# Adding the experts' gated rows to x2 in DRAM with an accumulating indirect store, in place of a table of two rows per token

### What does this kernel compute?

```python
x = x + concat([y_pool, y_conv]) @ w_out + b_out          # called x2 in the kernel
hm = rms_norm(x, norm2_g)
# the best group of four, then the two best experts of its eight; p_grp is the group's probability
gates = p_grp * (top_p / jnp.sum(top_p, axis=-1, keepdims=True))
# tokens sorted by expert and padded to blocks of 128 rows
def expert(xblk, e):
    return (jax.nn.silu(xblk @ w_eg[e]) * (xblk @ w_eu[e])) @ w_ed[e]      # w_eg, w_eu 1024x512, w_ed 512x1024
y = jnp.zeros((N + 1, D)).at[buf_tok].add(yb * buf_gate[:, None])
x = x + y[:N]
out = rms_norm(x, norm_f_g)
```

### Which lines change?

The block's rows are scaled by their gates when ScalarE copies them out of PSUM, and the indirect store adds them to x2 in DRAM (`compute_op=ALU.add`). For this the gates are written to a small table in DRAM once, and for each block a second indirect DMA gathers the 128 gates of its rows (4 bytes each), by s_idx; the store goes by g_idx. Rows of hm and x2 lie in DRAM with token (tile t, row p) at row p*9+t, padded to 1152 rows; the 64 spare rows of the last tile are filled by two small loads. The table y2, its 18 loads, the 18 combines, and the ordering of a token's two experts (swap) are gone. The nine loads of x2, which went out as buffers came free at the loop's end, go out after the last store has landed.

```diff
+        gate_dram = nc.dram_tensor("gate_scratch", [2 * NROWS, 1], F32).ap()
+        hm_tiles = hm_dram.rearrange("(p t) d -> t p d", t=NT)
+        x2_tiles = x2_dram.rearrange("(p t) d -> t p d", t=NT)
...
+            for tiles in (hm_tiles, x2_tiles):
+                sp.dma_start(tiles[NT - 1][ROWS[NT - 1]:P, :], x_sample[0, 0:P - ROWS[NT - 1], :]).then_inc(spare_in, 16)
...
-                sp.dma_start(x2_dram[t * P:t * P + ROWS[t], :], xt[t % 2][0:ROWS[t], :]).then_inc(x2_out[t % 2], 16)
+                sp.dma_start(x2_tiles[t][0:ROWS[t], :], xt[t % 2][0:ROWS[t], :]).then_inc(x2_out[t % 2], 16)
...
-            for t in range(NT):
-                if t == NT - 1:
-                    sp.wait_ge(ix_done, 2)
-                elif t % 2 == 0:
-                    sp.wait_ge(low_done, upto(rest, 2 + t // 2 - RING))
-                sp.dma_start(x_in[t][0:ROWS[t], :], x2_dram[t * P:t * P + ROWS[t], :]).then_inc(f_x[t], 16)
             sp.dma_start(gf_bc, norm_f_g.partition_broadcast(P)).then_inc(gf_in, 16)
-            sp.wait_ge(scat, 32 * rest + 32)
-            for t in range(NT):
-                load_y2(0, t)
+            sp.wait_ge(ix_done, 2)
+            sp.wait_ge(low_done, upto(rest, 1))
             sp.wait_ge(sc_all, 1)
             for t in range(NT):
-                load_y2(1, t)
+                sp.dma_start(x_in[t][0:ROWS[t], :], x2_tiles[t][0:ROWS[t], :]).then_inc(f_x[t], 16)
...
-            def result(blk, down_used):
+            def result(blk, b, down_used):
                 act.wait_ge(piece_used, down_used)
                 act.wait_ge(scat, 16 * blk + 16)
-                act.activation(ye, ye_ps, ACT.Copy).then_inc(ye_done, 1)
+                act.wait_ge(gate_in, 16 * blk + 16)
+                act.activation(ye, ye_ps, ACT.Copy, scale=slot_gate[b][:, 0:1]).then_inc(ye_done, 1)
...
-            for t in range(NT):
-                combine(0, t)
-            for t in range(NT):
-                combine(1, t)
-                if t == 0:
-                    dve.wait_ge(gf_in, 16)
-                else:
-                    final(t - 1)
-            final(NT - 1)
+            dve.wait_ge(gf_in, 16)
+            for t in range(NT):
+                final(t)
...
             def scatter(at, rows=ye):
-                pool.indirect_dma_start(out=y2_dram,
+                pool.indirect_dma_start(out=x2_dram,
                                         out_offset=bass.IndirectOffsetOnAxis(ap=at, axis=0),
                                         in_=rows, in_offset=None,
-                                        bounds_check=last_row, oob_is_err=False).then_inc(scat, 16)
+                                        bounds_check=last_row, oob_is_err=False,
+                                        compute_op=ALU.add).then_inc(scat, 16)
...
+            def gate_rows(blk, b, copies):
+
+                pool.tensor_copy(cur[:, 2:3], s_idx[:, bass.ds(blk, 1)]).then_inc(cur_done, 1)
+                pool.wait_ge(cur_done, copies)
+                pool.sem_inc(cur_seen, 1)
+                pool.indirect_dma_start(out=slot_gate[b][:, :], out_offset=None, in_=gate_dram,
+                                        in_offset=bass.IndirectOffsetOnAxis(ap=cur[:, 2:3], axis=0),
+                                        bounds_check=last_gate, oob_is_err=False).then_inc(gate_in, 16)
...
+            pool.wait_ge(gates_done, 1)
+            pool.dma_start(gate_dram.rearrange("(p n) o -> p (n o)", p=P),
+                           gates_m.rearrange("p t k -> p (t k)")).then_inc(gate_out, 16)
+            pool.wait_ge(gate_out, 16)
+
             def body(i, overflow):
                 for b in (0, 1):
-                    next_rows(2 * i + b + 3, 4 * i + 1 + 2 * b)
-                    store_rows(2 * i + b, 4 * i + 2 + 2 * b)
+                    next_rows(2 * i + b + 3, 6 * i + 1 + 3 * b)
+                    gate_rows(2 * i + b, b, 6 * i + 2 + 3 * b)
+                    store_rows(2 * i + b, 6 * i + 3 + 3 * b)
 
             rest = pair_loop(pool, body)
-            store_rows(2 * rest, 4 * rest + 1)
-            store_rows(2 * rest + 1, 4 * rest + 2)
+            for b in (0, 1):
+                gate_rows(2 * rest + b, b, 6 * rest + 1 + 2 * b)
+                store_rows(2 * rest + b, 6 * rest + 2 + 2 * b)
```

More of the change, by code:

```diff
@@ L73, in sem @@
             return ctx.enter_context(nc.semaphore(name))
-        hm_dram = nc.dram_tensor("hm_scratch", [T, D], F32).ap()
-        x2_dram = nc.dram_tensor("x2_scratch", [T, D], F32).ap()
-        y2_dram = nc.dram_tensor("y2_scratch", [2 * T, D], F32).ap()
+        NROWS = P * NT
+        hm_dram = nc.dram_tensor("hm_scratch", [NROWS, D], F32).ap()
+        x2_dram = nc.dram_tensor("x2_scratch", [NROWS, D], F32).ap()
+        gate_dram = nc.dram_tensor("gate_scratch", [2 * NROWS, 1], F32).ap()
+        hm_tiles = hm_dram.rearrange("(p t) d -> t p d", t=NT)
+        x2_tiles = x2_dram.rearrange("(p t) d -> t p d", t=NT)
         SZ_BIG = 2 * KD * T
@@ L137, in trunk_kernel @@
         prod_t = r_s2[:, D + 2 * NT * E:D + 2 * NT * E + 2 * E].rearrange("p (k e) -> p k e", e=E)
-        assert 2 * T < 4096 and NT == KD + 1 and 2 * KD * (T - D) >= KD * P and SEQ == KD * P
+        assert 2 * NROWS < 4096 and NT == KD + 1 and 2 * KD * (T - D) >= KD * P and SEQ == KD * P
         hots = ([big[:, 2 * KD * D + i * P:2 * KD * D + (i + 1) * P] for i in range(KD)] +
@@ L165, in trunk_kernel @@
             place("x_last", AT_HTR, D)[:, :]]
-        y_at = [[AT_BIG + (2 + t // 2) * HP + (t % 2) * D for t in range(NT - 1)] + [AT_ARENA + LOW_AT[1] * HP],
-                [AT_BIG + (0, 1, 6, 7)[t // 2] * HP + (t % 2) * D for t in range(NT - 1)] + [AT_ARENA + LOW_AT[1] * HP + D]]
-        y_in = [[place(f"y_in{k}_{t}", y_at[k][t], D)[:, :] for t in range(NT)] for k in range(2)]
         junk_f = arena[:, LOW_AT[0] * HP:LOW_AT[0] * HP + D]
@@ L205, in trunk_kernel @@
         edif = sb("edif", [P, NT])
-        gates = sb("gates", [P, 2, NT])
+        gates_m = sb("gates", [P, NT, 2])
+        gates = gates_m.rearrange("p t k -> p k t")
+        slot_gate = [sb("slot_gate0", [P, 1]), sb("slot_gate1", [P, 1])]
         gtmp = sb("gtmp", [P, 2, NT])
-        swap = sb("swap", [P, NT])
-        rowv = sb("rowv", [P, 2 * NT])
         pref = sb("pref", [P, NT + 1, E])
@@ L222, in trunk_kernel @@
         g_idx = sb("g_idx", [P, NBLK + 2], U32)
-        cur = sb("cur", [P, 2], U32)
+        cur = sb("cur", [P, 3], U32)
         warm = sb("warm", [P, 1])
@@ L281, in trunk_kernel @@
         f_x = [sem(f"f_x{t}") for t in range(NT)]
-        f_in = [[sem(f"f_in{k}_{t}") for t in range(NT)] for k in range(2)]
-        gf_in, f_acc, f_sum, f_sd, f_rs, f_y = map(sem, ("gf_in", "f_acc", "f_sum", "f_sd", "f_rs", "f_y"))
+        gf_in, f_sum, f_sd, f_rs, f_y = map(sem, ("gf_in", "f_sum", "f_sd", "f_rs", "f_y"))
+        gates_done, gate_out, gate_in, spare_in = map(sem, ("gates_done", "gate_out", "gate_in", "spare_in"))
         f_out = sem("f_out")
@@ L459, in _ @@
                 sp.wait_ge(x2_done, t + 1)
-                sp.dma_start(x2_dram[t * P:t * P + ROWS[t], :], xt[t % 2][0:ROWS[t], :]).then_inc(x2_out[t % 2], 16)
+                sp.dma_start(x2_tiles[t][0:ROWS[t], :], xt[t % 2][0:ROWS[t], :]).then_inc(x2_out[t % 2], 16)
                 sp.wait_ge(hm_done, t + 1)
-                sp.dma_start(hm_dram[t * P:t * P + ROWS[t], :], hm[t % 2][0:ROWS[t], :]).then_inc(hm_out[t % 2], 16)
+                sp.dma_start(hm_tiles[t][0:ROWS[t], :], hm[t % 2][0:ROWS[t], :]).then_inc(hm_out[t % 2], 16)
                 if t + 2 < NT:
@@ L481, in _ @@
                 sp.dma_start(raw[n], src[:, half * HP:(half + 1) * HP]).then_inc(raw_in[n], 16)
-            for s in range(2):
-                sp.wait_ge(x2_out[s], 16 * len(range(s, NT, 2)))
-            for t in range(NT):
-                if t == NT - 1:
-                    sp.wait_ge(ix_done, 2)
-                elif t % 2 == 0:
-                    sp.wait_ge(low_done, upto(rest, 2 + t // 2 - RING))
-                sp.dma_start(x_in[t][0:ROWS[t], :], x2_dram[t * P:t * P + ROWS[t], :]).then_inc(f_x[t], 16)
-            sp.dma_start(gf_bc, norm_f_g.partition_broadcast(P)).then_inc(gf_in, 16)
-            def load_y2(k, t):
-                src = y2_dram[2 * t * P:2 * (t * P + ROWS[t]), :].rearrange("(p k) n -> p k n", k=2)[:, k, :]
-                sp.dma_start(y_in[k][t][0:ROWS[t], :], src).then_inc(f_in[k][t], 16)
-            sp.wait_ge(scat, 32 * rest + 32)
-            for t in range(NT):
-                load_y2(0, t)
+            sp.dma_start(gf_bc, norm_f_g.partition_broadcast(P)).then_inc(gf_in, 16)
+            sp.wait_ge(ix_done, 2)
+            sp.wait_ge(low_done, upto(rest, 1))
             sp.wait_ge(sc_all, 1)
             for t in range(NT):
-                load_y2(1, t)
+                sp.dma_start(x_in[t][0:ROWS[t], :], x2_tiles[t][0:ROWS[t], :]).then_inc(f_x[t], 16)
             for t in range(NT):
@@ L770, in body @@
                         high(i, at + n)
```

(48 more changed lines are left out.)

### What does the profiler show before the change?

The page is one execution under the profiler, slowest core; times in us unless marked ns, Lnnn a source line. Parts: engine busy times, 40 slices in busy tenths (PEclk is TensorE's granted clock), DMA queues, the critical chain, the costliest instruction groups (busy, mean ns, idle before and its releaser), DMA issues.

```text
span 1068.4 us, 13431 instructions
## 1 busy us (share of the span) xinstructions
PE 945.7 (89%) x4446; PEld 774.7 (73%) x4446; DVE 865.0 (81%) x967; ACT 635.7 (59%) x623; POOL 293.1 (27%) x324
## 2 busy tenths in 40 slices
PE   4999999896898783969999999999999999999920
PEld 3888888574687563758888888888888888888720
DVE  6289998969756646889889898989898989898658
ACT  7244453563531103648787878787878787878515
POOL 2178688375153101002121212121212121212010
PEclk8999999897998875879999999999999999999965
DMA  8221111121351142579999999999999999999877
GB/s 265 82 61 40 40 40 45 37 104 45 133 217 60 69 153 90 214 262 368 379 377 390 389 391 383 402 384 384 384 392 372 384 384 374 380 385 384 296 248 273
DMA packets 67531, 268.63 MB, mean 251 GB/s; under 512 B 15359, under 2 KB 28159, under 8 KB 42921
## 3 DMA queue, kind: packets, MB, share of 16 engines
q1 hardware_dynamic: 57993, 250.36, 63.0%
q0 software_dynamic: 9504, 17.85, 4.4%
HBM read 254.09 MB, written 30.86 MB: 267 GB/s over the span
## 4 chain that ended last, share of the span: by engine, by line
PE 84%; DVE 6%; ACT 3%; DMA 3%; issue 3%; POOL 1%; SPq 0%; DVEq 0%; POOLq 0%; ACTq 0%
PE ps L1076 11%; PE ps L1074 11%; PE ps L1075 11%; PE ps L925 8%; PE ps L1088 6%; PE ps L1090 6%; PE ps L1089 6%; PE ps L801 5%; PE ps L802 5%; PE ps L803 5%; PE ps L1063 3%; PE ps L980 2%; PE ps L1095 1%; PE ps L839 1%; DMA arena<-hm_scratch,g_idx 1%
## 5 line engine op out<-in xcount | busy, mean ns | idle before, releaser
L726 ACT ACTIVATE big<-arena 128x2048 fp32r<-128x2048 f32 x192 | 362.5, 1913 | 70.4 <-PE ps L1090 38.6
L1525 DVE TENSOR_TENSOR low<-arena,big 128x2048 fp32r<-128x2048 f32 x126 | 285.2, 2285 | 39.8 <-ACT big L726 39.8
L1074 PE MATMUL ps<-big,ring 128*128 128x512 f32 x512 | 204.4, 399 | 2.4 <-DVE ring L1530 2.4
L1076 PE MATMUL ps<-big,ring 128*128 128x512 f32 x512 | 202.4, 395 | 0.0
L1525 DVE TENSOR_TENSOR big<-arena,big 128x2048 fp32r<-128x2048 f32 x66 | 151.0, 2289 | 16.5 <-ACT big L726 16.2
L1208 DVE SCALAR_TENSOR_TENSOR ps<-arena,cols,ps 128x512 f32<-128x512 f32 (+1 forms) x174 | 137.2, 788 | 6.0
L925 PE MATMUL ps<-big,ring 128*128 128x512 f32 (+1 forms) x432 | 113.4, 423 | 14.0 <-DVE ring L1274 7.1
L1074 PEld LDWEIGHTS ps<-big,ring 128*128 128x128 f32 x512 | 96.9, 189 | 22.1 <-DVE ring L1530 2.8
L925 PEld LDWEIGHTS ps<-big,ring 128*128 128x128 f32 (+1 forms) x432 | 84.6, 199 | 38.6 <-DVE ring L1274 7.5
L1076 PEld LDWEIGHTS ps<-big,ring 128*128 128x128 f32 x512 | 96.9, 189 | 21.2
L1088 PE MATMUL ps<-big,hT 128*128 128x512 f32 x256 | 103.0, 402 | 10.1 <-DVE hT L1540 10.1
(11 more groups left out here) (240 smaller groups left out, 1394.7 us busy)
## 6 DMA issues: line engine op xcount, KB each, us to landing
arena<-in_w_eg SPq DMA_DIRECT2D x64, 1024.0 KB, 7.5
arena<-in_w_eu SPq DMA_DIRECT2D x64, 1024.0 KB, 7.2
arena<-in_w_ed SPq DMA_DIRECT2D x64, 1024.0 KB, 7.6
arena<-in_x_prompt SPq DMA_DIRECT2D x16, 512.0 KB, 4.5
y_in<-y_scratch SPq DMA_DIRECT2D x16, 512.0 KB, 7.8
arena<-in_w_in SPq DMA_DIRECT2D x12, 512.0 KB, 3.6
arena<-in_w_out SPq DMA_DIRECT2D x8, 512.0 KB, 3.9
x_scratch<-arena SPq DMA_DIRECT2D x8, 512.0 KB, 2.6
```

The costliest lines, as they stand in the source:

```text
L726: act.activation(we_h[n % RING], raw[n % RING], ACT.Copy).then_inc(high_done, 1)
L1074: pe.matmul(out, part_h[b][:, k, :], wh[:, q, :], start=(k == 0), stop=False)
L1076: ins = pe.matmul(out, part_l[b][:, k, :], wh[:, q, :], start=False, stop=(k == KD - 1))
L1525: dve.tensor_tensor(we_l[n % RING], raw[n % RING], we_h[n % RING].bitcast(F32), ALU.subtract).then_inc(low_done, 1)
```

### How long did it take before?

| | |
|---|---|
| time, median of 3 runs | 1068.87 us (1068.7 to 1072.86) |
| profiled execution, its time | 1070.19 us |
| its span | 1068.4 us, mean granted clock 0.925 |
| busy | PE 945.7 us (89%), DVE 865.0 (81%), ACT 635.7 (59%), POOL 293.1 (27%) |
| chain that ended last | PE 84%, DVE 6%, ACT 3%, DMA 3%, issue 3% |
| queue of SyncE's loads and stores | 57993 packets, 250.36 MB, 63.0% of 16 engines |
| queue of GpSimd's indirect DMA | 9504 packets, 17.85 MB, 4.4% |

### What happened to the run time?

Slower: a run takes 0.53% more time than it did.

The changed kernel takes 1076.75 us (median of 10 runs, 1073.14 to 1081.36) against 1070.65 us for the kernel before in the same rounds (10 runs, 1067.37 to 1077.67): ratio 1.0053, 95% interval 1.003 to 1.0077. It is half a per cent slower, where some 7 us less (1062 us) had been forecast. The profiled execution took 1074.36 us, its span is 1072.6 us, the mean granted clock 0.930.

A forecast was written before the change was run, and what follows sets the result against it. It took TensorE as full in the loop (DMA share also 1.00), unslowed by the change, and the gain as the tail's: span near 1060 against 1068.4, 8 us less; 1 us given back at the loop's start makes 1062 us, range 1054 to 1077.

The forecast's parts named there:

- I expect it to cost ScalarE at most 1 us a block and TensorE nothing: Expert loop: the added gates' gather delays ScalarE by up to 1 us a block, since the block's sum is read a block later.
- strongest way to the other side: Expert loop: add's reads through full DMA engines cost 0.7 us a block, 20 us over 29 blocks: 1081 us; slower 0.20.
- not 2.3: Expert loop: GpSimd issues the gather of 128 gates some 2.3 us behind the gather of rows.
- The forecast of 8 us less: Tail: only the norm is left after the last store, so the span ends near 1060 instead of 1068.4 us.
- as forecast (6 to 8): Tail: the last store, in quiet queues but reading and adding, takes 6 to 8 us, against 8.26 before.
- not 1.6: Tail: each of nine norm tiles takes 1.6 us (1.18 + 0.30 + about 0.1 handshake), 14.4 us in all.
- not ScalarE as forecast: Tail: ScalarE paces the remaining norm, at 1.6 us a tile.
- the gates' way to DRAM: Loop's start: GpSimd waits once, 0 to 2 us, for the gates to reach DRAM.

### Why was the prediction wrong?

The prediction was 1062 us, a gain of some 7 us, in the range 1054 to 1077; the kernel took 1076.75 us, at the range's upper end, and lost half a per cent.

**Main cause.** The add in the indirect store costs 23.9 us: with the store writing instead of adding, and all else of the change kept, the kernel took 1052.88 us instead of 1076.75. Between their profiled executions lie 21.4 us, 18.45 before the last rows leave PSUM and 2.95 in the last store. In the loop over the experts the 16 DMA engines have no time to spare (DMA share 1.00 before the change). A row of 4 KB takes 328 ns of an engine when it is added and 159 ns when it is written. For the 2176 rows (1088 tokens, two experts each) that is 2176 x 169 ns / 16 = 23.0 us, which the weights' loads must do without. That this is so near 23.9 is in part luck: the loop's first eight blocks lost nothing (the eighth block's rows left PSUM at 601.46 us with the add and at 601.62 without), and for the 24 behind them the count gives 17.2 us, where the loop lost 18.45.

The loss is one of DMA load and not of the add as such: with the add kept but the experts' input rows not fetched, the time fell to 1056.38 us and TensorE missed no microsecond between 620 and 920 us. A second plain store in place of the add made the kernel about as slow (1072.51 us against 1053.85 with one plain store, no gates' gather in either), but there TensorE's stops ended on late input rows (12.8 us between 500 and 990 us), and not on the split weights. Whether the full resource is best counted as engine time or as bytes, with the row that the add reads among them, the runs leave open.

**The step that failed.** "I expect it to cost ScalarE at most 1 us a block and TensorE nothing": this reckoned the loop's price from the gates alone. The add in the store stood in the sum at nothing, without a reason; it cost 18.45 us in the loop. The prediction gave the right mechanism as its strongest way to the other side, with 0.7 us a block and 20 us in all, and did not put it into the forecast. The row that showed TensorE at 100.00 of 100.00 us showed the DMA share at 1.00 as well. Two resources were full at once: TensorE had nothing to gain from a faster DMA, and everything to lose from a slower one. The changed kernel kept pace with the old one for eight blocks, perhaps as long as weights loaded ahead lasted, which no run tests (the eighth block's rows left PSUM at 601.46 us against 603.20), and then fell behind by 0.89 us a block (the 30th at 1014.57 against 996.71: 17.86 + 1.74 us over 22 blocks).

How full the engines were shows in one packet. The Trainium skill, "DMA: Bandwidth & Descriptors", section Bandwidth, has 425 GB/s measured for a load of 16 MB, and the trace agrees: a weight packet of 8 KB most often takes 309 ns, 26.5 GB/s for one engine and 424 for 16. With the rows of hm and the stores among them, the loop moved 385 to 390 GB/s. The Trainium skill, same page, in "Issuing engines are not separate DMA queues", holds that queues of several issuing engines do not bring DMA engines of their own; the trace agrees, as between 600 and 970 us GpSimd's queue went from 8.4% to 12.8% of the engines and SyncE's from 91.7% to 87.2%.

**The gates.** That the gather of gates would cost TensorE nothing was right. That it would cost ScalarE at most 1 us a block was not: GpSimd issued it 3.25 us behind the gather of rows, not 2.3, as that gather's own instruction took 2.26 us where it had taken 1.04, and ScalarE stood 32.6 us for gates between 500 and 990 us, 1.25 us for each of its 26 copies. Gathered but not waited for, the gates left the time at 1076.42 us. In the kernel whose store only writes ScalarE stood 85.7 us for gates, and TensorE missed no microsecond between 620 and 920 us. ScalarE had that time to spare. The profile's chain of the changed kernel gives 11% of the span to the gates' DMA; taking the wait away changed the time by 0.3 us.

**The tail.** The forecast of 8 us less was nearly right: from the last copy out of PSUM to the end it is 33.5 us instead of 43.9, 10.4 us less. The store took 6.21 us, as forecast (6 to 8). The tiles follow each other at 1.40 us (1056.03 - 1054.63) and not 1.6, and VectorE's scaling (1.28 us) paces them, not ScalarE as forecast: the chain runs from one scaling to the next. Some of that went back: the last store of the output is issued at 1067.07 us and the span ends 5.5 us later, where it was 3.3 us before (1065.06 to 1068.4), perhaps because the nine output stores are now issued within 12 us (1055.94 to 1067.57) instead of 20 (1045.33 to 1065.56); no run tests it.

**The loop's start.** 0 to 2 us were put down for the gates' way to DRAM. It can't be told: the first block's rows leave PSUM between 472.2 and 478.8 us in the eight profiles, in no order that follows the edits.

### What carries over to other kernels?

When TensorE and the DMA engines both read full, price every added DMA operation in engine time (packets times their own duration over 16), and let it count on the path; a row added in DRAM was worth two rows written, and the count of 23.0 us stood against 18.45 us measured in the loop. Traffic that is taken out at the end of the kernel does not pay for traffic put into a full loop: here the change moved 8.4 MB fewer in all by the packets (260.27 against 268.63), about as many if the 8.9 MB that the adds must read are counted, and was slower. A wait that a change brings to an engine with slack, however long in the list, is to be tested by taking it away before it is blamed.

### What did the runs show of the hardware?

- An indirect store that adds to DRAM: 328 ns for 4 KB on one DMA engine in the busy loop, against 159 ns for the plain store. The Trainium skill, "DMA: Bandwidth & Descriptors", section "SDMA does more than copy", places such arithmetic inside the DMA engines; that it takes their time is what the trace shows. In the tail, with no other load under way, the packets of an added row take the same 328 ns (median of 56), against 159 ns for a plain one, and the whole store 6.2 us against 3.3 us.
- Gathering 128 numbers of 4 bytes costs the DMA engines next to nothing (packets of 32 B at 15 ns and of 4 B at 9 ns) and GpSimd 2.3 to 2.9 us a time: its busy time in the 300 us stretch rose from 50.59 to 153.47 us, and fell to 103.95 us without the gather. The rest of the rise is there with the add and no gather of gates, and not with neither (49.85 us).
- At a DMA share of 1.00 and with TensorE fed in full, the packets recorded 385 GB/s in one kernel (plain stores) and 368 in another (adding stores, no input rows fetched): the bytes of an adding store's packets leave out what the add must read.
